# A mixture-of-experts block: the final rows transferred per choice, the last norm staggered and halved

**Trace summary.** The page is one execution under the profiler, slowest core; times in us unless marked ns, Lnnn a source line. Parts: engine busy times, 40 slices in busy tenths (PEclk is TensorE's granted clock), DMA queues, the critical chain, the costliest instruction groups (busy, mean ns, idle before and its releaser), DMA issues. The chain is left out here.

```text
span 1420.1 us, 17021 instructions
## 1 busy us (share of the span) xinstructions
PE 1186.0 (84%) x5606; PEld 608.1 (43%) x5606; DVE 393.9 (28%) x753; ACT 239.4 (17%) x368; POOL 161.1 (11%) x291
## 2 busy tenths in 40 slices
PE   7999999999949997888777878787787878888870
PEld 6888888888823332223222322232232223222220
DVE  6755555564731111111111111111111111111115
ACT  6433223332201111001100110011011001100111
POOL 1000000000011211111111111111111111111101
PEclk9999999999969999999999999999999999999995
DMA  8533333335289999999999999999999999999964
GB/s 295 217 102 91 89 92 100 89 103 193 84 347 403 408 406 412 411 403 414 408 411 411 415 412 418 413 418 416 415 408 413 411 405 413 409 417 412 416 275 178
DMA packets 75858, 459.86 MB, mean 324 GB/s; under 512 B 13248, under 2 KB 13248, under 8 KB 26560
## 3 DMA queue, kind: packets, MB, share of 16 engines
q1 hardware_dynamic: 70560, 451.23, 80.1%
q0 software_dynamic: 5280, 8.40, 1.8%
HBM read 453.63 MB, written 10.81 MB: 327 GB/s over the span
## 5 line engine op out<-in xcount | busy, mean ns | idle before, releaser
L670 PE MATMUL bank<-ring,arena 128*64 128x512 f32 x2048 | 500.4, 638 | 165.1 <-DMA ring<-in_w_up 163.0
L670 PEld LDWEIGHTS bank<-ring,arena 128*64 128x64 f32 x2048 | 152.7, 145 | 510.1 <-issue 306.7
L694 PE MATMUL y_ps<-ring,arena 128*64 128x512 f32 x1024 | 233.8, 598 | 3.2 <-ACT arena L830 1.0
L1109 DVE COPY arena<-bank 128x512 f32<-128x512 f32 x64 | 44.3, 692 | 684.6 <-PE bank L658 684.6
L520 PE MATMUL bank<-ring_r 128*128 128x512 f32 x640 | 200.0, 394 | 8.6 <-DVE ring_r L882 8.6
L830 ACT ACTIVATE arena<-bank 128x256 f32<-128x256 f32 x64 | 24.5, 383 | 650.2 <-PE bank L682 650.2
L520 PEld LDWEIGHTS bank<-ring_r 128*128 128x128 f32 x640 | 119.7, 189 | 32.7 <-issue 8.6
L520 PE MATMUL bank<-ring_r,arena_r 128*128 128x512 f32 x320 | 125.2, 391 | 0.0
L694 PEld LDWEIGHTS y_ps<-ring,arena 128*64 128x64 f32 x1024 | 69.3, 136 | 119.6 <-issue 115.1
L442 POOL DMA_INDIRECT y_rows<-arena,sca_idx x64 | 56.9, 889 | 547.1 <-issue 492.6
L1119 DVE COPY arena<-y_ps 64x512 f32<-64x512 f32 x64 | 44.3, 693 | 152.3 <-PE y_ps L694 152.3
(11 more groups left out here) (151 smaller groups left out, 633.5 us busy)
## 6 DMA issues: line engine op xcount, KB each, us to landing
ring<-in_w_gate SPq DMA_DIRECT2D x128, 1024.0 KB, 22.3
ring<-in_w_up SPq DMA_DIRECT2D x128, 1024.0 KB, 28.4
ring<-in_w_down SPq DMA_DIRECT2D x128, 1024.0 KB, 28.5
arena<-in_w_in SPq DMA_DIRECT2D x56, 512.0 KB, 3.6
ring<-y_rows SPq DMA_DIRECT2D x4, 1024.0 KB, 7.9
arena<-in_w_out SPq DMA_DIRECT2D x7, 512.0 KB, 3.3
ring<-in_xT SPq DMA_DIRECT2D x4, 512.0 KB, 6.8
resid<-in_x SPq DMA_DIRECT2D x1, 2048.0 KB, 7.8
```

The lines of the kernel that those rows point to most:

```text
L670: last = pe.matmul(bank[b][k * CAP:(k + 1) * CAP, :], xs[b][:, c, :], ring[:, 3 * s + k, c * FE:(c + 1) * FE], start=(c == 0), stop=(c == ...
L694: last = pe.matmul(bank[4 + b][h * CAP:(h + 1) * CAP, :], hidT[:, c, :], ring[:, 3 * s + DOWN, c * D + h * HALF:c * D + (h + 1) * HALF], s ...
L1109: dve.tensor_copy(xs[b].rearrange("p c r -> p (c r)"), bank[6]).then_inc(xs_ready, 1)
```

**Timings so far.**

- median of three runs: 1423.82 us (1422.01 to 1423.86)
- time of the profiled execution: 1421.85 us
- its span in the profile: 1420.1 us
- PE busy: 1186.0 us (84%)
- DVE busy: 393.9 us (28%)
- ACT busy: 239.4 us (17%)
- POOL busy: 161.1 us (11%)
- HBM read, over the span: 453.63 MB, 327 GB/s with the writes
- `ring<-in_w_gate`, `in_w_up`, `in_w_down`: 128 transfers of 1024 KB each
- `ring<-y_rows`: 4 transfers of 1024 KB, median 7.9 us from issue to landing

**Task.**

```python
def _rmsnorm(x, g):
    y = x32 * lax.rsqrt(jnp.mean(x32 * x32, axis=-1, keepdims=True) + EPS)
    return y * g

x = x + (sigmoid(gA) * yA + sigmoid(gB) * yB) @ W_o      # gated token mixers
h2 = _rmsnorm(x, g_ffn)
# hierarchical routing: one of 8 groups, then the top 2 of its 8 experts
#   hid = silu(xe @ w_gate[e]) * (xe @ w_up[e]);  y = hid @ w_down[e]
x = x + sum over the token's 2 choices of gate[k] * y[k]
return _rmsnorm(x, g_final)
```

**Patch.**

- The read-back is eight transfers of 512 KB, first choice and second choice of each tile, each with its own semaphore.
- `g_fin` is multiplied by 32, the root of D, once, so `msq` is the plain sum of squares plus EPS * D. The gate weights are waited for once.
- VectorE's order per tile is: first choice of t, `msq` of t - 1, finish of t - 2, second choice of t.
- The last tile's second choice, squares, finish and store are done in two halves of 512 columns; the two sums of squares are added in the operation that makes `msq`.

```diff
...
@@ -371,12 +372,21 @@
             for s in range(2):
                 sp.wait_ge(scattered[s], scatters)
             for t in range(NT):
-                sp.dma_start(ring[:, t, 0:2 * D].rearrange("p (k d) -> p k d", k=2),
-                             y_dram.rearrange("(k t) d -> t k d", k=2)[t * P:(t + 1) * P]).then_inc(y_in[t], 16)
-            for t in range(NT):
+                for k in range(2):
+                    sp.dma_start(ring[:, t, k * D:(k + 1) * D],
+                                 y_dram.rearrange("(k t) d -> t k d", k=2)[t * P:(t + 1) * P, k, :]
+                                 ).then_inc(y_in[t][k], 16)
+            def store_out(t, cols):
+                sp.dma_start(out[t * P:(t + 1) * P, cols], ring[:, 5, t * D + cols.start:t * D + cols.stop]
+                             ).then_inc(out_stored, 16)
+
+            for t in range(NT - 1):
                 sp.wait_ge(out_ready, t + 1)
-                sp.dma_start(out[t * P:(t + 1) * P, :], ring[:, 5, t * D:(t + 1) * D]).then_inc(out_stored, 16)
-            sp.wait_ge(out_stored, 16 * NT)
+                store_out(t, slice(0, D))
+            for h in range(2):
+                sp.wait_ge(out_ready, NT + h)
+                store_out(NT - 1, slice(h * HALF, (h + 1) * HALF))
+            sp.wait_ge(out_stored, 16 * (NT + 1))
 
 
         @block.gpsimd
@@ -855,11 +866,18 @@
                 hidT_copy(n0 + NE - 1)
                 y_half(n0 + NE - 1, i0 + NE // 2 - 1, 1)
 
-            for t in range(NT):
-                act.wait_ge(comb1, t + 1)
-                if t >= 1:
-                    act.wait_ge(fsq, t)
-                act.activation(sq_dump, resid[:, t, :], ACT.Square, accum_out=ssq[:, t:t + 1]).then_inc(fsq, 1)
+            def out_square(n, t, cols, sums):
+
+                act.wait_ge(comb1, n + 1)
+                if n >= 1:
+                    act.wait_ge(fsq, n)
+                act.activation(sq_dump[:, 0:cols.stop - cols.start], resid[:, t, cols], ACT.Square,
+                               accum_out=sums).then_inc(fsq, 1)
+
+            for t in range(NT - 1):
+                out_square(t, t, slice(0, D), ssq[:, t:t + 1])
+            out_square(NT - 1, NT - 1, slice(0, HALF), ssq[:, NT - 1:NT])
+            out_square(NT, NT - 1, slice(HALF, D), ssq_last[:])
 
 
         @block.vector
@@ -1163,34 +1181,51 @@
                     rank_onehot(t, p + 1)
 
 
+
             dve.wait_ge(gf_in, 16)
-
-            def combine(t):
-                dve.wait_ge(weights_ready, t + 1)
-                dve.wait_ge(y_in[t], 16)
+            dve.tensor_scalar(g_fin, g_fin, 32.0, None, ALU.mult).then_inc(gf_scaled, 1)
+            dve.wait_ge(weights_ready, NT)
+            dve.wait_ge(gf_scaled, 1)
+
+            def first_choice(t):
+                dve.wait_ge(y_in[t][0], 16)
                 dve.scalar_tensor_tensor(resid[:, t, :], ring[:, t, 0:D], gate_w[:, t, 0:1], resid[:, t, :],
                                          ALU.mult, ALU.add).then_inc(comb0, 1)
+
+            def second_choice(t, cols=slice(0, D)):
+                dve.wait_ge(y_in[t][1], 16)
+                dve.wait_ge(comb0, t + 1)
+                dve.scalar_tensor_tensor(resid[:, t, cols], ring[:, t, D + cols.start:D + cols.stop],
+                                         gate_w[:, t, 1:2], resid[:, t, cols], ALU.mult, ALU.add).then_inc(comb1, 1)
+
+            def norm(t):
+                dve.wait_ge(fsq, t + 1)
+                dve.tensor_scalar(msq[:, t:t + 1], ssq[:, t:t + 1], EPS * D, None, ALU.add).then_inc(fms, 1)
+
+            def finish(t, cols=slice(0, D)):
+                dve.wait_ge(frs, t + 1)
+                dve.scalar_tensor_tensor(ring[:, 5, t * D + cols.start:t * D + cols.stop], resid[:, t, cols],
+                                         rst[:, t:t + 1], g_fin[:, cols], ALU.mult, ALU.mult).then_inc(out_ready, 1)
+
+
+            for t in range(NT - 1):
+                first_choice(t)
                 if t >= 1:
-                    mean_square(t - 1)
-                dve.wait_ge(comb0, t + 1)
-                dve.scalar_tensor_tensor(resid[:, t, :], ring[:, t, D:2 * D], gate_w[:, t, 1:2], resid[:, t, :],
-                                         ALU.mult, ALU.add).then_inc(comb1, 1)
-
-            def mean_square(t):
-                dve.wait_ge(fsq, t + 1)
-                dve.tensor_scalar(msq[:, t:t + 1], ssq[:, t:t + 1], 1.0 / D, EPS, ALU.mult, ALU.add).then_inc(fms, 1)
-
-            def finish(t):
-                dve.wait_ge(frs, t + 1)
-                dve.scalar_tensor_tensor(ring[:, 5, t * D:(t + 1) * D], resid[:, t, :], rst[:, t:t + 1], g_fin,
-                                         ALU.mult, ALU.mult).then_inc(out_ready, 1)
-
-            combine(0)
-            for t in range(1, NT):
-                combine(t)
-                finish(t - 1)
-            mean_square(NT - 1)
-            finish(NT - 1)
+                    norm(t - 1)
+                if t >= 2:
+                    finish(t - 2)
+                second_choice(t)
+            first_choice(NT - 1)
+            finish(NT - 3)
+            norm(NT - 2)
+            for h in range(2):
+                second_choice(NT - 1, slice(h * HALF, (h + 1) * HALF))
+            finish(NT - 2)
+            dve.wait_ge(fsq, NT + 1)
+            dve.scalar_tensor_tensor(msq[:, NT - 1:NT], ssq[:, NT - 1:NT], EPS * D, ssq_last[:], ALU.add, ALU.add
+                                     ).then_inc(fms, 1)
+            for h in range(2):
+                finish(NT - 1, slice(h * HALF, (h + 1) * HALF))
 
 
 _ORDER = (1, 0, 3, 4, 2, 6, 5)
```

More of the change, by code:

```diff
@@ L114, in build @@
         ssq = sb("ssq", [P, NT])
+        ssq_last = sb("ssq_last", [P, 1])
         msq = sb("msq", [P, NT])
@@ L238, in build @@
         pass_closed = sem("pass_closed")
-        y_in = [sem(f"y_in{t}") for t in range(NT)]
+        y_in = [[sem(f"y_in{t}{k}") for k in range(2)] for t in range(NT)]
         totals = sem("totals")
         gf_in, weights_ready = sem("gf_in"), sem("weights_ready")
-        comb0, comb1, fsq, fms, frs, out_ready, out_stored = (sem(n) for n in
-            ("comb0", "comb1", "fsq", "fms", "frs", "out_ready", "out_stored"))
+        comb0, comb1, fsq, fms, frs, gf_scaled, out_ready, out_stored = (sem(n) for n in
+            ("comb0", "comb1", "fsq", "fms", "frs", "gf_scaled", "out_ready", "out_stored"))
         def passes(eng):
```

**Estimate beforehand.** The end was taken as bound by the chain of expert-row read-back, VectorE, then one store. Gains of 1.25 + 0.5 + 0.6 = about 2.4 us gave 1421.4 us, range 1420.0 to 1423.6.

**Effect.** Change in run time: -0.16%.

| | before | after |
|---|---|---|
| median (14 runs each) | 1421.68 us (1420.4 to 1423.86) | 1419.74 us (1418.13 to 1421.24) |
| ratio | | 0.9984, 95% interval 0.9976 to 0.9992 |
| time of the profiled execution | 1421.85 us | 1420.23 us |
| its span | 1420.1 us | 1418.5 us |

The kernel is faster by 0.16%. The three runs of before that stood ahead of the prediction had a median of 1423.82 us; over 14 runs the median of that same kernel is 1421.68 us, and over the 19 runs taken beside the experiments it is 1421.98 us.

The account below looks back on a forecast made before the run.

Parts of the forecast that it names:

- The starting point: Time before the change from which 2.4 us was subtracted: 1423.82 us, median of three runs, giving 1421.4 us.
- Half a transfer lands 1.25 us sooner: Read-back of tile 0: half the first transfer should land about 1.25 us earlier, so VectorE's first combining operation starts sooner.
- The others stay ahead of their use: Read-back after the first half: the other transfers land before VectorE needs them; no loss counted.
- strongest way to a slower kernel: Read-back: eight transfers share DMA engines, first half up to 7 us late, about 1428 us; slower by over 0.2%: 0.08.
- GpSimd's stops: VectorE waiting for GpSimd's power: norm one tile later removes one of two 0.47 us stops, about 0.5 us.
- The halves: Last tile on VectorE: earlier squares and half-store against two more operation starts and an exposed last power; counted as nothing.
- The half store: Last store, behind VectorE's last operation: carries half as much, an estimated 0.6 us less than 2.6.
- The scaling of `g_fin`: Before the expert rows land: the scaling falls into VectorE's idle time; no cost counted.

**Why the prediction was near in its size, by luck, and wrong in its number.**

The change made the kernel faster by 1.9 us (medians of 14 runs: 1421.68 to 1419.74 us, ratio 0.9984). The prediction forecast 2.4 us less and 1421.4 us, with a range of 1420.0 to 1423.6, and 1419.74 lies under it.

The main cause, shown: VectorE no longer stops for GpSimd's power. The kernel before had three such stops on the way, 0.47, 0.44 and 0.44 us, and all three are gone. With the loads put back to 1 MB, so that only the later norm (each tile's finish one step further back in VectorE's order) and the halves of the last tile were left, VectorE needed 16.05 us from its first to its last operation in place of 17.39, 1.34 us less. The stretch from the issue of the last scatter (the part before it varies by as much as the gain) to the end of the span took 32.77 us, against 34.34 before and 32.45 with the whole change. So 1.57 of the 1.89 us do not need the split of the loads.

Point by point:

- **The starting point, the step that put the number out of range.** The forecast subtracted its gain from 1423.82 us, the median of three runs, two of which were the highest of the 14 known later (median 1421.68). A gain of 2.4 us from there would have been 1419.3 us, less than 0.5 from what was measured. The three runs themselves spread over 1.85 us, nearly the size of the gain; their lowest was 1422.01.
- **Half a transfer lands 1.25 us sooner: right.** VectorE started 3.68 us after the first issue in place of 4.93. The page "DMA: Bandwidth & Descriptors" of the Trainium skill (section "Anatomy of one DMA — SWDGE (gpsimd) path") has the moving time as bytes over 436 GB/s behind a fixed part, for transfers that GpSimd issues; that is an estimated 1.2 us for half a megabyte. The trace agrees with 1.25 for these, which SyncE issues.
- **"The others stay ahead of their use": wrong.** The first half of tile 1 is the third transfer and landed 7.0 us after the first issue (1388.63 to 1395.62); VectorE wanted it at 1394.98 and stopped 0.66 us. With the split put alone into the kernel before, the stop was 0.78 us. By the 2.55 us per megabyte of the four large transfers the third half would have landed 3.68 + 2.55 = 6.2 us after the first issue. The forecast's strongest way to a slower kernel was that the smaller transfers share the DMA engines, which would bring the first half up to 7 us late. That did not happen, but something of it may be in the 0.8 us, for the transfers did not strictly follow one another: when the first half (0.52 MB) landed, 0.88 MB had been moved, and when the third landed 2.2 MB, where three halves are 1.57. How much of the delay this explains stays open, as with the split alone it was 2.0 MB at a landing after 7.1 us. All in all the split costs VectorE 0.83 us of its 1.25: joined again, the stretch is only 0.32 us longer, and the medians of the two kernels, 1419.89 and 1419.74 us, do not show whether the split is worth anything.
- **GpSimd's stops, two of 0.47 us of which one was counted as gone, 0.5 us: the mechanism right, the size wrong.** There were three, and all are gone. A stop costs 0.52 to 0.56 us from start to start, more than its record. With the later norm alone two of them went, and VectorE came to its last power 1.11 us sooner. The forecast feared that the power would be held back as long as VectorE had work. It is held back only until the operation in flight ends, and needs 0.40 to 0.45 us from there, even with the next VectorE operation already running: it began at 1397.08, 0.05 us behind the start of the second choice of tile 1 (1397.03 to 1398.31), and ended at 1398.76, within the next operation. One operation between the power and the finish therefore covers it whole.
- **The halves, counted at nothing on VectorE: wrong.** With the last tile done whole, the power of tile 2 waited for an operation of 1.28 us and VectorE stopped 0.44 us; with halves it gets in after 0.71 us and the finish of tile 2 does not wait. Less their additional operation start this is 0.38 us. Whole, the stretch took 33.08 us, 0.63 more, of which 0.16 us is a load that landed later.
- **The half store, counted at 0.6 us: the wrong path, and worth nothing.** The forecast let the kernel end with VectorE's last operation and the store behind it. 256 KB landed in 2.0 us and 512 KB in 2.6, but the store is not what ends the kernel. It ends with GpSimd, whose DRAIN, an instruction at the end of the program, begins with its last power and takes 11.13 us in all eight profiles. From the start of the last power to the end of the span it is 11.29 to 11.38 us, with whole stores and half ones, and SyncE, which waits for the last store to land, is through with that 6.6 us or more before the end. What makes the DRAIN so long is not shown.
- **The scaling of `g_fin`, put into idle time: right.** It took 0.69 us at 1387.76, before the first load was issued.

The sum as measured, up to the last power: 1.25 (start) + 1.11 (later norm, two stops) + 0.38 (halves, the third stop) - 0.83 (what the split costs on VectorE: 0.74 for the stop for tile 1 from start to start, the rest separate waits) = 1.91 us. The last three terms are differences of VectorE's time from its first operation to the start of the last power: 15.54 us before, 14.43 with the later norm alone, 14.05 with the halves as well, 14.88 with the split as well. Each rests on one profile. The forecast of 2.4 us came near by luck: it had 0.6 us too little for the stops and 0.4 for the halves, and 0.6 too much for the store and 0.8 for the split.

The page "SBUF — State Buffer" of the Trainium skill says under "Who interferes with whom" that a VectorE instruction with two inputs in SBUF contends with a GpSimd instruction that reads SBUF, that the ports they share are an exclusive lock, and that issue order decides who blocks. The trace agrees for the power: where it starts 0.11 us or more behind, it ends 0.40 to 0.45 us after VectorE's operation. It does not agree for VectorE: with a power of 0.54 to 0.58 us beside it, its operation took 1.28 to 1.31 us, the same as alone within 0.03, so it did not wait for the whole power.

**What to carry to other kernels.**

When two engines of which one holds back the other hand a small result to and fro, put one full operation of the busy engine between the small step and its use: that covered a step of 1.5 us and took away stops of 0.44 to 0.47 us each, without making the step faster. A transfer cut in two brings its first half sooner, but check the second and third piece against the moment of their use; here the head start of 1.25 us met a stop of 0.66. Before a last store is made smaller, look at which engine ends the program: here the store had landed more than 6 us before the end, and GpSimd's last operation with the 11.13 us of its DRAIN behind it set the end. When a gain is smaller than the spread of the runs, forecast the difference from the rows and place the absolute number by the lowest and highest run, not by a median of three.

**What the runs showed of the hardware.**

GpSimd's power and the VectorE operation that starts beside it run a race of some hundredths of a microsecond. In the eight profiles VectorE's operation is always recorded as the first to start. A power that started 0.11 to 0.17 us after it was held back 14 times out of 14: it ended 0.40 to 0.45 us after that operation, and took 1.51 to 1.61 us, or 0.98 where the operation was a half. At 0.04 to 0.05 us it was held back twice (1.68 us) and went through six times (0.54 to 0.58 us). At 0.01 to 0.02 us it went through twice (0.54 us). What decides between the two at 0.04 to 0.05 us is not shown. Beside such a power VectorE's operation took 1.28 to 1.31 us, at most 0.03 us longer than alone. So a wait more on VectorE can save a stop of 0.44 us and cost less than that: two idle waits put into the kernel before, ahead of each second choice from tile 1 on, took away two stops of 0.44 us and brought VectorE from 17.39 to 16.71 us. It is no tool to build on, as hundredths decide it. It also means that an experiment that adds a wait beside such a pair measures the race as well: with the split of the loads alone the stretch was 0.97 us shorter, and in it two stops of 0.44 us had vanished in this way.

GpSimd's DRAIN at the end of the program took 11.133 to 11.135 us in all eight profiles, against 0.013 us for SyncE's and 1.32 to 1.46 us for VectorE's, and it was the last to end. So in this kernel the moment of GpSimd's last operation sets the end of the program.
